# Storing the normalised token rows from ScalarE's DMA queue instead of SyncE's, in a two-layer encoder trunk with a mixture of experts

## What was changed

The four stores of a layer leave SyncE's program and go into ScalarE's. ScalarE issues the store of tile t-1 after its copy of the transposed tile t, and that of the last tile after the loop, each ahead of the gate exponentials of the same tile. SyncE keeps the load of the second pair's `gu`, the load of the third `dn` and of the next gain; the gain now waits explicitly for all normalised rows. Sizes, sources and targets of all transfers stay as they are.

```diff
             def moe_loads(L):
                 B = NPAIR * L
-                for t in range(NT):
-                    if t == NT - 1:
-                        sp.wait_ge(p_o, 8 * (L + 1))
-                        sp.dma_start(gu[1], w_gu[L, 1, :, :]).then_inc(w_gs[1], 16)
-                    sp.wait_ge(s_h, NT * (2 * L + 1) + t + 1)
-                    sp.dma_start(h_dram[L][t * P:(t + 1) * P, :], HTOK[1][:, t, :]).then_inc(r_hd, 16)
+                sp.wait_ge(p_o, 8 * (L + 1))
+                sp.dma_start(gu[1], w_gu[L, 1, :, :]).then_inc(w_gs[1], 16)
 
                 sp.wait_ge(r_lg, 4 * (L + 1))
                 sp.dma_start(dn[2], w_dn[L, 2, :, :]).then_inc(w_ds[2], 16)
+                sp.wait_ge(s_h, NT * (2 * L + 2))
                 sp.dma_start(GAIN[2 * L + 2], gains[2 * L + 2, :, :]).then_inc(ld_gain, 16)
@@
             def moe(L):
                 n = 2 * L + 1
 
+                def store_h(t):
+                    act.wait_ge(s_h, NT * n + t + 1)
+                    act.dma_start(h_dram[L][t * P:(t + 1) * P, :], HTOK[1][:, t, :]).then_inc(r_hd, 16)
+
                 def gate_exps(t):
@@
                        ACT.Copy).then_inc(r_xa, 1)
                     if t:
+                        store_h(t - 1)
                         gate_exps(t - 1)
+                store_h(NT - 1)
                 gate_exps(NT - 1)
```

## The program it belongs to

```python
h = rmsnorm(x, norm_ffn[layer])
x = x + hier_moe(h, ...)
# hier_moe: top-1 of 4 groups, top-2 of the 8 experts in that group, for every token
#   out += comb * ((silu(h @ w_gate[e]) * (h @ w_up[e])) @ w_down[e])
# 32 experts: w_gate, w_up 1024x256 each, w_down 256x1024
```

## The kernel as it stood

| what | value |
|---|---|
| time, median of 3 runs | 1368.92 us (1363.8 to 1369.19) |
| time of the profiled execution | 1369.4 us, span 1367.6 us |
| busy: PE, DVE, ACT, POOL | 83%, 27%, 20%, 16% of the span |
| chain that ended last | PE 64%, DMA 24%, DVE 4%, ACT 3% |
| of the chain, loads of `w_gu` | 21% |
| SyncE's hardware queue q1 | 254.82 MB, 44.8% of 16 engines |
| GpSimd's software queue q0 | 16.80 MB, 3.3% |
| GpSimd's idle time ended by the stores to `h_dram` | 27.0 us in 2 waits |

### One profiled run, no edit

The page is one execution under the profiler, slowest core; times in us unless marked ns, Lnnn a source line. Parts: engine busy times, 40 slices in busy tenths (PEclk is TensorE's granted clock), DMA queues, the critical chain, the costliest instruction groups (busy, mean ns, idle before and its releaser), DMA issues.

```text
span 1367.6 us, 14570 instructions
## 1 busy us (share of the span) xinstructions
PE 1139.9 (83%) x5994; PEld 572.2 (42%) x5994; DVE 366.8 (27%) x839; ACT 268.4 (20%) x613; POOL 225.3 (16%) x250
## 2 busy tenths in 40 slices
PE   5999999998589879598878882999999598887881
PEld 3444444666479735333222221446445333222220
DVE  2511220332456523411111114003823311111114
ACT  3111211305334121111111111103721111111111
POOL 1000000242744000111111002002610111011002
PEclk9999999799899989799998896999999699998996
DMA  9211100000000350669999995004400679999974
GB/s 365 77 62 60 65 0 0 0 0 0 2 3 2 145 245 31 257 268 420 430 428 432 428 419 229 1 0 184 206 0 32 252 282 429 429 430 430 427 309 193
DMA packets 26682, 272.64 MB, mean 199 GB/s; under 512 B 7072, under 2 KB 7600, under 8 KB 16688
## 3 DMA queue, kind: packets, MB, share of 16 engines
q1 hardware_dynamic: 17392, 254.82, 44.8%
q0 software_dynamic: 9216, 16.80, 3.3%
HBM read 265.29 MB, written 23.07 MB: 211 GB/s over the span
## 4 chain that ended last, share of the span: by engine, by line
PE 64%; DMA 24%; DVE 4%; ACT 3%; issue 2%; POOL 2%; SPq 0%; POOLq 0%; DVEq 0%; ACTq 0%
DMA arena<-w_gu_dram 21%; PE bank L535 14%; PE bank L869 12%; PE bank L843 8%; PE bank L976 5%; PE bank L653 3%; PE bank L576 2%; PE bank L877 2%; PE bank L583 2%; PE bank L519 1%; PE bank L1006 1%; PE bank L997 1%; PE bank L1019 1%; DVE arena L1724 1%; PE bank L980 1%
## 5 line engine op out<-in xcount | busy, mean ns | idle before, releaser
L869 PE MATMUL bank<-arena 128*64 128x512 f32 x1024 | 256.1, 658 | 55.9 <-DMA arena<-w_gu_dram 54.1
L535 PE MATMUL bank<-arena 128*128 128x512 f32 x448 | 194.7, 593 | 0.7 <-ACT arena L1062 0.7
L869 PEld LDWEIGHTS bank<-arena 128*64 128x64 f32 x1024 | 78.7, 150 | 231.0 <-issue 157.6
L877 PE MATMUL bank<-arena 128*64 128x512 f32 x512 | 116.9, 598 | 19.2 <-ACT arena L1231 19.2
L535 PEld LDWEIGHTS bank<-arena 128*128 128x128 f32 x448 | 84.6, 190 | 107.9 <-issue 107.0
L843 PE MATMUL bank<-arena 128*128 128x512 f32 x256 | 115.8, 606 | 0.0
L1925 POOL DMA_INDIRECT yk_dram<-arena x32 | 32.1, 1002 | 431.1 <-DVE arena L1678 431.1
L1672 DVE TENSOR_TENSOR arena<-arena,bank 128x256 f32<-128x256 f32 x32 | 13.5, 421 | 301.8 <-ACT arena L1227 301.8
L843 PEld LDWEIGHTS bank<-arena 128*128 128x128 f32 x256 | 48.2, 193 | 55.0 <-issue 54.9
L976 PE MATMUL bank<-arena 128*128 128x512 f32 x160 | 68.9, 593 | 0.8 <-ACT arena L1062 0.8
L1227 ACT ACTIVATE arena<-bank 128x256 f32<-128x256 f32 x32 | 12.3, 384 | 288.8 <-PE bank L869 288.8
(11 more groups left out here) (237 smaller groups left out, 1313.2 us busy)
## 6 DMA issues: line engine op xcount, KB each, us to landing
arena<-w_gu_dram SPq DMA_DIRECT2D x32, 4096.0 KB, 23.1
arena<-w_dn_dram SPq DMA_DIRECT2D x32, 2048.0 KB, 28.7
arena<-w_in_dram SPq DMA_DIRECT2D x7, 2048.0 KB, 8.8
arena<-w_out_dram SPq DMA_DIRECT2D x2, 4096.0 KB, 12.8
arena<-yk_dram SPq DMA_DIRECT2D x16, 512.0 KB, 7.3
arena<-w_qkv_dram SPq DMA_DIRECT2D x3, 2048.0 KB, 23.0
h_dram<-arena SPq DMA_DIRECT2D x8, 512.0 KB, 2.6
arena<-mconst_dram SPq DMA_DIRECT2D x1, 2816.0 KB, 18.5
```

Of the source, the lines that this page charges most:

```text
L535: i = mm(pb[m % 4][:, :], wchunk[c % 3][:, k, (m % 4) * P:(m % 4 + 1) * P], HT[:, k, :], start=(k == 0), stop=(k == KT - 1))
L869: i = mm(out[cols, :], xT[:, k, cols], w[:, h, k, :], start=(k == 0), stop=(k == KT - 1))
L877: i = mm(pb[5 + c][cols, :], aT[:, f, cols], w[:, h, f, c * U:(c + 1) * U], start=(f == 0), stop=(f == 1))
```

## Measured

The kernel needs nearly the same time, 0.45% more.

The kernel became slightly slower: 1372.88 us at the median (1371.63 to 1377.99, 8 runs) against 1366.22 us before (1362.08 to 1375.55, 8 runs), a ratio of 1.0045 with a 95% interval of 1.0025 to 1.0064. That is 6.1 us (3.4 to 8.7).

The account below looks back on a forecast made before the run. TensorE waits for the gather, which waits for the last store; behind it the weight stream sets the rate. 5 to 6 us later landing less about 2: 3 lost per layer, 1369 to 1375; predicted 1374 us, range 1357 to 1381.

Parts of the forecast that it names:

- The step that carried the forecast: Between routing and first expert: the last store leaves the 4 MB load's queue but shares its DMA engines; small rows fare poorly.
- The store's chance to be free of the 4 MB load: Last store to h_dram, before the gather: at most 6.1 us a layer to save, since token ids are ready at 567.65.
- What makes the last store late: Third store issued about 2 us ahead in the same queue, 2 MB load beside or ahead: 2.1 to 2.6 MB more.
- the later landing: Fourth store's landing before the gather: 2.1 to 2.6 MB more ahead at 430 GB/s, 5 to 6 us more per layer.
- the gather, which then runs alone: Gather of rows for the first expert, after the stores: being then alone, it gives back about 2 us.
- The sum: Whole kernel: 3 us lost per layer, 6 in all, from 1369 to 1375 us; slower was given 0.38.
- the opposite case: Engines share evenly by bytes, fourth store lands before the ids: nearly 6 us saved per layer, 1358 us; faster given 0.34.
- That the loss reaches the end in full: After the gather the stage runs back to back, then at the weight stream's rate: loss or saving arrives whole, once per layer.

## Afterwards

### Why the prediction was right

The main cause of the slower time: two stores of 0.5 MB now go late and through a second queue, beside the loads of weights, and the DMA engines serve the two queues about row for row. While both held work, SyncE's queue moved 196 packets and 4.11 MB, ScalarE's 194 packets and 0.73 MB. So the weights, with the 2 MB load that is issued after the last store, pass ahead of its end; the gather starts 16.9 us after that store's issue, where it had started after 12.2, and the first expert's transposes come 2.15 us later in one layer and 2.06 in the other.

- **The step that carried the forecast, that a second queue does not take a small store out from behind the weights.** Right. The store's chance to be free of the 4 MB load was worth up to 6.1 us a layer, the wait beyond the token ids; none of it came, since rows are shared one for one and not bytes for bytes. The prediction had this from a hint alone: gathers take 25.8 us at the median among the weights, and the first, which it took to have little beside it, 6.84. In fact 1.13 MB of SyncE's queue moved beside that first gather. The counts of rows show the sharing itself.
- **What makes the last store late: the third store, now issued late ahead of it, and the 2 MB load, now beside it.** Right, and they act together, through the second queue. With only the fourth store in ScalarE's queue the gather came 12.8 and 12.7 us after the store's issue in the two layers; with the third store late but all in SyncE's queue, 12.5 and 13.7 us; with the whole change, 16.9 and 16.6 us, against 12.2 and 11.3 before. With the whole change but the 2 MB load held until the stores had landed, 12.8 and 12.7 us.
- **The terms.** 5 to 6 us were set for the later landing, from 2.1 to 2.6 MB more ahead of it: the 2 MB load and the third store. The start of the gather moved by 4.7 and 5.4 us. For the middle one of the 16 DMA engines the term was about right: of the store's 16 signals of completion, one from each, the middle one came 6.1 us later after the issue, in both layers. But the gather waits for the last signal, and that came 2.6 us behind the middle one in the kernel before (1.7 in the second layer) and 1.2 (1.0) with the change. So part of the old wait was one engine's lag, which the prediction did not see and which did not grow. About 2 us were set for the gather, which then runs alone; it gave back 2.5 and 3.3. So the loss per layer was 2.1 us, not 3.
- **The sum.** 4.2 us in the two layers by the traces, 6 forecast, 6.1 measured (3.4 to 8.7). That 6 and 6.1 agree so closely is luck: the traces explain 4.2, and the other 1.9 lie within the interval and were not traced. The range, 1357 to 1381 us, also held the 1358 of the opposite case, in which the store comes free, and the chances (0.38 slower, 0.34 faster) hardly chose; what speaks for the prediction is the mechanism. The stretch from the issue of the last store to the first transposes, read from one traced execution of each kernel, agrees with the times of all kernels that were run in sign and order. The first ratio is to the 1366.22 us of the kernel before in one series of runs, the others to its 1368.17 us in a later one. Two of them, 0.9980 and 1.0010, are no sure difference:

| kernel | stretch, both layers, us | against before | time against before (interval) |
|---|---|---|---|
| before | 19.07 + 18.10 | | |
| the change | 21.22 + 20.16 | +4.2 us | 1.0045 (1.0025 to 1.0064) |
| only the fourth store in ScalarE's queue | 17.00 + 16.82 | -3.4 us | 0.9980 (0.9956 to 1.0004) |
| third store late, all in SyncE's queue | 19.36 + 20.35 | +2.5 us | 1.0010 (0.9994 to 1.0026) |
| the change, 2 MB load held until the stores have landed | 22.64 + 21.94 | +7.4 us | 1.0066 (1.0042 to 1.0090) |

- **That the loss reaches the end in full.** Right. Outside the two stretches, from the first layer's transposes on, the traced executions took 768.9 us before and 768.8 with the change; the other three kernels took 767.1 to 769.5. No kernel of the table won back what it lost here.

Open stays whether the fourth store alone in ScalarE's queue makes the kernel faster: its stretch is 3.4 us shorter, but the interval of its time reaches 1. Rows of another length were not tried, so the sharing row by row is read from the counts of packets, not from a run that changes them. Why one engine ended its share of a store later than the others stays open too.

The Trainium skill, DMA: Bandwidth & Descriptors, section "Issuing engines are not separate DMA queues", says that DMAs of all issuing engines run on the same 16 DMA engines and interleave; the counts above agree. The same page, section "Queues, rings and completion order", has each engine go round the queues by packets of typically 9 to 17 descriptors. A store has 8 rows for each engine, so by that rule, taking a row as one descriptor, one turn would carry it whole. Here the counts stay level at 196 to 194 over 12 us, and two stretches of 1.3 and 1.4 us each hold 16 rows of either queue, one for each engine. That is one row at a turn, and the measurement decides.

### What to carry to other kernels

A second DMA queue was no priority lane here: beside a queue with rows of 16 and 32 KB, a store of 4 KB rows got one row for each of theirs, and what the first queue issued meanwhile went ahead of its end. When a store is moved to another engine's program, look at when that engine reaches the issue: here the third store, which had been long done before, came to stand late and ahead of the one that mattered. Price the landing and the read that follows it together: holding the 2 MB load back brought the gather's start from 16.9 to 12.8 us after the store's issue, but the gather then took 9.8 us instead of 4.3, and the kernel became slower still.

### What the runs showed of the hardware

The 16 DMA engines did not end a store together, and the last one set its landing: in the kernel before, 15 of the store's 16 signals had come by 571.4 us and the last at 573.5, and 1.5 MB of the load behind the store had moved by the time the gather was released. Small rows ran fast when alone: in the kernel with the 2 MB load held, between 566 and 568 us, when the 4 MB load had ended, ScalarE's queue (q10) moved 0.61 MB in 2 us, where it had moved 0.07 to 0.14 MB in 2 us beside the weights.

```profile
q10 hardware_dynamic: 176, 0.61, 74.3%
```
